# Queries projected behind keys and values, attention filled with the pointwise and output projections, distance-1 sums copied by ScalarE

**Profile.** How to read it: one execution, slowest core, us unless ns; L and a number is a source line. 1 busy time by engine, 2 the same in 40 slices (tenths; PEclk the granted TensorE clock), 3 DMA queues, 4 the chain that set the end, 5 groups by cost and what they waited for, 6 DMA issues and landing times.

```text
span 1622.8 us, 27923 instructions; the slowest of 8 cores (1606.9 to 1622.8 us)
## 1 busy us (share of the span) xinstructions
PE 1543.7 (95%) x10572; PEld 772.9 (48%) x10572; DVE 625.9 (39%) x859; ACT 622.5 (38%) x927; POOL 280.1 (17%) x180
## 2 busy tenths in 40 slices
PE   2999999999999999999999999989999997989999
PEld 0444444444445555555444444445555554434444
DVE  2413223413411343333450001467788877321211
ACT  2541542453331022212466312058888887300000
POOL 1012440341302322442000000002222221100000
PEclk8999999999999999999999999999999999989999
DMA  9782344134141343335267831155555448796554
GB/s 244 139 217 68 108 137 143 43 127 143 47 83 36 67 100 84 63 76 94 61 156 159 175 54 39 65 140 118 123 122 123 110 101 198 178 267 172 188 156 130
DMA packets 171393, 196.90 MB, mean 121 GB/s; under 512 B 112384, under 2 KB 132864, under 8 KB 165248
## 3 DMA queue, kind: packets, MB, share of 16 engines
q1 hardware_dynamic: 163344, 155.27, 33.2%
q0 software_dynamic: 7920, 39.85, 15.9%
HBM read 180.86 MB, written 54.07 MB: 145 GB/s over the span
## 4 chain that ended last, share of the span: by engine, by line
PE 88%; ACT 4%; DMA 3%; DVE 2%; issue 2%; SPq 0%; ACTq 0%; DVEq 0%
PE PP L604 14%; PE PP L638 14%; PE PP L445 14%; PE PP L425 14%; PE PP L1200 11%; PE PP L935 7%; PE PP L1041 4%; PE PP L686 3%; ACT pt L1113 3%; PE PP L1005 3%; DMA xr<-xres 2%; PE PP L618 1%; DMA xp<-xT 1%; DVE pt L1153 1%; PE PP L434 1%
## 5 line engine op out<-in xcount | busy, mean ns | idle before, releaser
L425 PE MATMUL PP<-hT,wk 128*128 128x512 bf16 x1024 | 235.5, 384 | 6.8 <-DVE hT L408 6.8
L604 PE MATMUL PP<-hT,ring 128*128 128x416 bf16 x1280 | 229.1, 339 | 0.0
L445 PE MATMUL PP<-wv,hT 128*128 128x512 bf16 x1024 | 223.5, 379 | 0.0
L638 PE MATMUL PP<-hT,ring 128*128 128x512 bf16 x1024 | 221.5, 379 | 0.0
L1113 ACT ACTIVATE pt<-PP 128x1024 bf16<-128x1024 f32 x192 | 188.1, 1019 | 80.6 <-PE PP L1005 80.2
L1200 PE MATMUL PP<-wo,mix 128*128 128x512 bf16 x928 | 202.8, 382 | 8.1 <-DVE ot L1210 8.1
L604 PEld LDWEIGHTS PP<-hT,ring 128*128 128x128 bf16 x1280 | 125.1, 98 | 100.9
L425 PEld LDWEIGHTS PP<-hT,wk 128*128 128x128 bf16 x1024 | 100.9, 99 | 132.7 <-issue 14.9
L445 PEld LDWEIGHTS PP<-wv,hT 128*128 128x128 bf16 x1024 | 100.1, 98 | 122.9 <-issue 3.4
L638 PEld LDWEIGHTS PP<-hT,ring 128*128 128x128 bf16 x1024 | 100.2, 98 | 120.8
L1153 DVE TENSOR_TENSOR pt<-pt,masks 128x1024 bf16<-128x1024 bf16 x192 | 138.7, 737 | 42.0 <-ACT pt L1113 41.3
(11 more groups left out here) (92 smaller groups left out, 1494.3 us busy)
## 6 DMA issues: line engine op xcount, KB each, us to landing
xp<-xT SPq DMA_DIRECT2D x28, 1024.0 KB, 12.9
ring<-wsm POOLq DMA_DIRECT2D x40, 512.0 KB, 8.1
xr<-xres SPq DMA_DIRECT2D x64, 256.0 KB, 3.5
out<-ot SPq DMA_DIRECT2D x64, 256.0 KB, 2.2
kT_s<-kTo SPq DMA_DIRECT2D x16, 512.0 KB, 2.9
v_s<-vst SPq DMA_DIRECT2D x32, 256.0 KB, 3.5
kT<-kT_s SPq DMA_DIRECT2D x8, 1024.0 KB, 9.4
vcl<-v_s SPq DMA_DIRECT2D x32, 256.0 KB, 4.5
```

Source lines behind the costliest of these rows:

```text
L425: m = e.matmul(bank(KB[hp % 4]), lhsT=wk[hp][:, c, :], rhs=hT[:, c, (k % 4) * 512:(k % 4) * 512 + 512], start=(c == 0), stop=(c == 15))
L445: m = e.matmul(bank(6 + cb), lhsT=hT[:, c, t0:t0 + 128], rhs=wv[cb][:, c, :], start=(c == 0), stop=(c == 15))
L604: m = e.matmul(bank(b + n % 2)[:, 0:CH], lhsT=w[:, ck, :], rhs=hT[:, ck, CH * k:CH * k + CH], start=(ck == 0), stop=(ck == 15))
L638: m = e.matmul(bank(g), lhsT=w[:, ck, :], rhs=hT[:, ck, g * 512:g * 512 + 512], start=(ck == 0), stop=(ck == 15))
```

**Old kernel.**

- median of 3 runs: 1623.55 us
- span of the profiled execution, slowest core: 1622.8 us
- spans of the 8 cores: 1606.9 to 1622.8 us
- busy TensorE, VectorE, ScalarE, GpSimd: 95%, 39%, 38%, 17%
- first S matmul of attention, end of the last O: 1063.1 us, 1394.4 us
- output projection behind attention: 1394.4 us to the end
- busy in 1070 to 1394 us: PE, ACT, DVE: 289.0, 261.2, 254.5 of 324 us

**Computes.**

```python
h = rms_norm(x, norm_g)
z = h @ w_in
a_val, a_glu, a_gate, q, k, v, b_gate = jnp.split(z, SPLIT_POINTS, axis=-1)   # 1024 columns each

u = a_val * jax.nn.sigmoid(a_glu)
u = causal_depthwise_conv(u, conv_w, conv_b)                 # 31 taps
u = jax.nn.silu(layer_norm(u, conv_norm_g, conv_norm_b))
u = u @ conv_pw_w + conv_pw_b                                # pointwise projection
y_a = u * jax.nn.silu(a_gate)

q = rms_norm(q.reshape(bsz, s, N_HEADS, HEAD_DIM), q_norm_g)
k = rms_norm(k.reshape(bsz, s, N_HEADS, HEAD_DIM), k_norm_g)
v = v.reshape(bsz, s, N_HEADS, HEAD_DIM)
# (window, dilation) = (128, 1), (512, 4), (2048, 16); outputs mixed by softmax denominators
o = dilated_attention_mixture(q, k, v).astype(x.dtype)
y_b = o.reshape(bsz, s, ATTN_WIDTH) * jax.nn.silu(b_gate)

y = jnp.concatenate([y_a, y_b], axis=-1) @ w_out
return x + y
```

**Modification.**

- The 32 query blocks are projected right behind the last values, by the code of the keys (`pe_qs` and its parts), and stored to memory; each head pair's queries are loaded back with its keys. Their weights go over those of the keys.
- The pointwise projection (256 matmuls) and the convolution half of the output projection for three of four column blocks (384 matmuls) are done inside attention, 4 matmuls a step in the first 64 steps and 3 a step after, between S and O. VectorE adds `x` to each partial output, and it goes to memory (`part_s`, f32).
- Behind attention, 128 matmuls of the convolution half and 512 of the attention half are left. The partial outputs (or `x`) are loaded 20 blocks ahead, from ScalarE's queue behind attention; output tiles lie in pieces of 256 columns.
- The bank pair of distance 1 is copied to `acc` by ScalarE; the last product of the attention half goes from VectorE to GpSimd, straight to its place in SBUF. The round trip of `mix` through memory is gone.

```diff
+        load_ring(0)
+        for hp in range(8):
+            e.wait_ge(*T.at("kproj", (7, hp)))
+            e.dma_start(out=wk[hp][:], in_=wsm[24 + hp]).then_inc(*T.dma(f"wk{hp}", 1))
+        for n in range(1, 4):
...
+            if hp in (1, 2):
+                s = 2 * hp - 2
+                e.wait_ge(*T.at("pw", 8 * s + 7))
+                load_wo(e, s, s, 0)
             if hp:
                 gate_inverse(e, hp - 1, 2)
+                mix_b(e, hp - 1, 2)
                 gate_inverse(e, hp - 1, 3)
+                mix_b(e, hp - 1, 3)
...
+            if hp == 1:
+                e.wait_ge(*T.at("pw", 15))
+                load_wo(e, 1, 1, 0)
...
+        e.wait_ge(*T.at("part", 47))
+        load_wo(e, 2, 0, 8)
+        for i in (1, 2):
+            e.wait_ge(*T.at("oproj", 15))
+            load_wo(e, 2 - i, i, 8)
...
+    def mix_b(e, hp, g):
...
+        e.tensor_tensor(out=MB(hp)[:, 512 * g:512 * g + 512], in0=tot_of(hp, g)[0][:], in1=lnr[g % 2][:], op=ALU.mult
+                        ).then_inc(*T.up("mixb", (hp, g)))
...
+    def pe_qs(e):
+        for j in range(32):
+            hp, g = j // 4, j % 4
+            if g == 0:
+                e.wait_ge(*T.at(f"wk{hp}", 1))
+            e.wait_ge(*T.at("kTo", (7, j + 4) if j < 4 else ("q", j - 4)))
+            for c in range(16):
+                m = e.matmul(bank(KB[j % 4]), lhsT=wk[hp][:, c, :], rhs=hT[:, c, g * 512:g * 512 + 512], start=(c == 0), stop=(c == 15))
+            m.then_inc(*T.up("kproj", ("q", j)))
+            if j:
+                pe_qnorm(e, j - 1)
+
+    def pe_qnorm(e, j):
+        e.wait_ge(*T.at("ksq", ("q", j)))
+        e.wait_ge(*T.at("kln", ("q", j - 1) if j else (7, 7)))
+        e.matmul(bank(3), lhsT=onesbd, rhs=ksq[j % 2][:], start=True, stop=True).then_inc(*T.up("knorm", ("q", j)))
+
+    def act_qs(e):
+        for j in range(33):
+            if j < 32:
+                e.wait_ge(*T.at("kproj", ("q", j)))
+                e.wait_ge(*T.at("knorm", ("q", j - 2) if j >= 2 else (7, j + 6)))
+                e.activation(out=ksq[j % 2][:], in_=bank(KB[j % 4]), func=AF.Square).then_inc(*T.up("ksq", ("q", j)))
+            if j:
+                act_qfinish(e, j - 1)
+
+    def act_qfinish(e, j):
...
+    def dve_qs(e):
+        perm = lambda a: a.rearrange("p (j b) -> p b j", b=4)
+        for j in range(32):
+            hp, g = j // 4, j % 4
+            if g == 0:
+                e.wait_ge(*T.at(f"kst{hp % 2}", 7 if hp < 2 else ("q", hp - 2)))
+            e.wait_ge(*T.at("krs", ("q", j)))
+            e.scalar_tensor_tensor(out=kTo[hp % 2][:, g, :].rearrange("p (b j) -> p b j", b=4), in0=perm(bank(KB[j % 4])),
+                                   scalar=qkg[:, 0:1], in1=perm(kln[j % 2][:]), op0=ALU.mult, op1=ALU.mult
+                                   ).then_inc(*T.up("kTo", ("q", j)))
+
...
+            if it == 24 * 7 + 11:
+                e.wait_ge(*T.at("S", 24 * 7 + 7))
+                e.wait_ge(*T.at("O", 24 * 6 + 7))
+                for n in range(10):
+                    sp_xr(e, n)
...
+    FT = [(3, tt) for tt in range(16)] + [(cb, tt) for cb in range(3) for tt in range(16)]
+
+    def sp_xr(e, n):
+        cb, tt = FT[n]
...
+        e.dma_start(out=xrf[n % 20][:], in_=src).then_inc(*T.dma(f"xf{n % 20}", n))
+
+    def pair(a):
+        return a.rearrange("p (a n) -> p a n", a=2)
+
...
+    def part_at(n):
+        return 64 + (8 * n + 7) // 3 + 2
+
+    def sp_part(e, n):
+        if n == 0:
+            sp_parx(e, 0)
+            sp_parx(e, 1)
+        e.wait_ge(*T.at("pot", n))
+        if n + 2 < 48:
+            sp_parx(e, n + 2)
+        e.dma_start(out=pair(part_s[n]), in_=ot[n % 4]).then_inc(*T.dma(f"ost{n % 4}", ("p", n)))
+
+    def sp_parx(e, n):
+        e.dma_start(out=xr[n % 2][:], in_=rows(xres, n // 16, n % 16)).then_inc(*T.dma(f"xr{n % 2}", n))
+
+    def pe_fill(e, a, b):
+
+        for m in range(a, b):
+            n, c = m // 8, m % 8
+            if n < 32:
+                g, co = n // 8, n % 8
...
+                if c == 0:
+                    e.wait_ge(*T.at(*(("ya", n - 2) if n >= 2 else ("sum", n))))
+                x = e.matmul(bank(6 + n % 2), lhsT=pww[:, c, co * 128:co * 128 + 128], rhs=scm[c][:, g], start=(c == 0), stop=(c == 7))
+                if c == 7:
+                    x.then_inc(*T.up("pw", n))
...
+                x = e.matmul(bank(6 + n % 2), lhsT=sga[c][:, tt // 4, 128 * (tt % 4):128 * (tt % 4) + 128], rhs=woa[cb][:, c, :],
+                             start=(c == 0), stop=(c == 7))
+                if c == 7:
+                    x.then_inc(*T.up("part", n))
+
+    def fill_end(it):
+        return 4 * it + 4 if it < 64 else 256 + 3 * (it - 63)
+
...
+        if n < 32:
+            g, co = n // 8, n % 8
+            e.wait_ge(*T.at("pw", n))
+            if g == 0:
+                e.wait_ge(*T.at("gact", (8 + co, 3)))
+            e.scalar_tensor_tensor(out=sga[co][:, g], in0=bank(6 + n % 2), scalar=pwb[:, co:co + 1], in1=sga[co][:, g], op0=ALU.add,
...
+            e.wait_ge(*T.at("part", n))
+            e.wait_ge(*T.at(f"xr{n % 2}", n))
+            if n >= 4:
+                e.wait_ge(*T.at(f"ost{n % 4}", ("p", n - 4)))
+            e.tensor_tensor(out=ot[n % 4], in0=pair(bank(6 + n % 2)), in1=pair(xr[n % 2][:]), op=ALU.add).then_inc(*T.up("pot", n))
...
-            if GAP[it]:
-                j, k = GAP[it]
-                pe_q(e, j, 8 * k, 8 * k + 8)
-            if it - 24 * 7 in OUT2:
-                pe_out2(e, OUT2.index(it - 24 * 7))
+                pe_fill(e, fill_end(it - 1) if it else 0, fill_end(it))
...
+            n = it - 2
+            if 0 <= n < NIT and closes(n) and unit(n)[0] == 0:
+                x = unit(n)[2]
+                e.wait_ge(*T.at("O", n))
+                if n >= 24:
+                    e.wait_ge(*T.at("oev", (24 * (n // 24) - 1, 1)))
+                for h in range(2):
+                    a = acc[h][:, :, :, x - 2:x + 2, :].rearrange("p g b k a -> p (g b) k a")
+                    e.copy(out=a, in_=bank(4 + h).rearrange("p (k r a) -> p r k a", k=4, a=8)).then_inc(*T.up("acev", (n, h)))
...
+                if kind:
+                    e.wait_ge(*T.at("O", n))
+                    if i == 31:
+                        e.wait_ge(*T.at("mixc", 0))
+                    elif i >= 3:
+                        e.wait_ge(*T.at("mixb", divmod(i - 3, 4)))
+                    e.wait_ge(*T.at("acev", (24 * (n // 24) + 7, 1)))
+                    for h in range(2):
                         e.tensor_tensor(out=tot_of(n // 24, g)[h][:], in0=bank(4 + h), in1=acc[h][:, g].rearrange("p b m a -> p (b m a)"),
                                         op=ALU.add).then_inc(*T.up("oev", (n, h)))
...
+        def part_a(n):
+            cb, tt = FT[n]
+            for c in range(8):
+                e.matmul(bank((n + 6) % 8), lhsT=sga[c][:, tt // 4, 128 * (tt % 4):128 * (tt % 4) + 128], rhs=woa[0][:, c, :],
+                         start=(c == 0), stop=False)
+
+        def part_b(n, c0, c1):
+            cb, tt = FT[n]
+            for c in range(c0, c1):
+                m = e.matmul(bank((n + 6) % 8), lhsT=MB(c)[:, 128 * tt:128 * tt + 128], rhs=woa[WB[cb]][:, c, :],
+                             start=(cb != 3 and c == 0), stop=(c == 7))
+            if c1 == 8:
+                m.then_inc(*T.up("oproj", n))
+
+        e.wait_ge(*T.at("wo0", (3, 0)))
+        e.wait_ge(*T.at("pot", 46))
+        part_a(0)
+        e.wait_ge(*T.at("pot", 47))
+        part_a(1)
+        e.wait_ge(*T.at("exp", 191))
+        for n in range(2, 6):
+            part_a(n)
+        e.wait_ge(*T.at("wo1", (3, 8)))
+        e.wait_ge(*T.at("mixb", (6, 3)))
+        for n in range(6):
+            part_b(n, 0, 7)
+        for n in range(6):
+            e.wait_ge(*T.at("mixc", n // 4))
+            part_b(n, 7, 8)
+        for n in range(6, 64):
...
+            if n < 8:
+                e.wait_ge(*T.at("oev", (191, 1)))
+            else:
                 e.wait_ge(*T.at("ot", n - 8))
...
+            if cb == 3:
+                part_a(n)
+                e.wait_ge(*T.at("mixc", tt // 4))
+            elif tt == 0:
+                e.wait_ge(*T.at(f"wo{WB[cb]}", (cb, 8)))
+            part_b(n, 0, 8)
...
+            e.wait_ge(*T.at(f"ost{n % 4}", n - 4 if n >= 4 else ("p", 44 + n)))
+            e.tensor_tensor(out=ot[n % 4], in0=pair(bank((n + 6) % 8)), in1=pair(xrf[n % 20][:]), op=ALU.add).then_inc(*T.up("ot", n))
...
+        for n in range(10, 64):
+            if n >= 20:
+                e.wait_ge(*T.at("ot", n - 20))
+            sp_xr(e, n)
```

More of the change, by code:

```diff
@@ L56 @@
 RING = [(n, c) for c in range(8) for n in ("glu", "val")] + [("bg", c) for c in range(8)] + \
-       [("gate", c) for c in range(8)] + [("q", c) for c in range(8)]
+       [("gate", c) for c in range(8)]
 RI = {x: n for n, x in enumerate(RING)}
@@ L183, in build_once @@
[L183 to L186, removed]
+    pos[0] = R1
+    mixa = sb("mixa", [128, 8, 2, 4, 512], BF16)
```

(192 more changed lines are left out.)

199 lines of the change are left out of this document (50 added, 149 removed).

**Outcome.** Slower: a run takes 1.8% more time than it did.

The kernel after takes 1658.5 us (median of 5 runs, 1651.9 to 1914.8) against 1625.7 us before; the ratio is 1.0185, with a 95% interval of 1.0162 to 1.0209, about 30 us. The profiled execution has a span of 1650.0 us on its slowest core, beside 1622.8 us before.

| | before | after | difference | forecast |
|---|---|---|---|---|
| until the first scores | 1063.1 us | 1110.8 us | +47.7 | +45 |
| attention | 331.3 us | 396.1 us | +64.8 | +18 |
| output projection behind it | 228.4 us | 143.1 us | -85.3 | -85 |
| span | 1622.8 us | 1650.0 us | +27.2 | -22 |

A forecast was written before the change was run, and what follows sets the result against it. TensorE was taken to bound the kernel everywhere but in attention, where no engine is full. Outside attention -40 us, attention +18 (349 us), sum -22: 1602 us, between 1578 and 1627; chance 0.77 faster, 0.10 level, 0.13 slower.

The forecast's parts named there:

- The matmuls only move: Outside attention: query matmuls and norms add 101 us in front, pointwise ones leave (-56); behind, 640 matmuls stay of 994 (-78).
- The idle time behind attention: In the 44 us behind attention, most of TensorE's 7 us of idling should go.
- A step without filling: In attention: 0.90 us a step, 173 us for 192; with 640 fills at 0.22 us TensorE needs 314 us.
- ScalarE's copies and exp: At 32 distance-1 groups in attention: 2.3 us on ScalarE against 1.7 us of TensorE work, losing 0.6 each, 20 us.
- The sums of the other patterns and late masks: In attention, these stay on VectorE and cost about 15 us more.
- VectorE, with 80 evictions of filling: VectorE, relieved of query products and copies but taking 80 evictions, shouldn't bound; no time given.
- The way to the other side: Full ScalarE round per distance-1 handover, attention 365 us; last 48 output blocks DMA bound, 15 us more; about 1633 us.

**Why the prediction was wrong.**

The forecast was 1602 us for the change against 1623.6 before; it measured 1.0185 times the kernel before, about 30 us slower, outside the range of 1578 to 1627 us.

**The main cause.** In attention TensorE may not add the next products with the values (O) until a full pair of PSUM banks has been emptied; such a step is called a handover here. With the distance-1 sums copied by ScalarE, its in-order queue put a wait for O, two copies and in 14 of 32 cases an Ln and an Exp in front of the exp that the next scores need. The time from one step's scores to the next was 3.60 us in 14 places and 2.36 us in as many, where 1.65 or 1.87 was the work. Putting only the copies back on VectorE brought the ratio from 1.0185 to 1.0067 (19 us), and moving only the Ln and Exp by one step, with the copies left on ScalarE, brought it to 1.0074 (18 us). The second cause is that the filling, 640 independent matmuls for TensorE, was spread evenly, 3 or 4 a step, so that it no longer covered the time in which banks are emptied; in groups of 8 in the steps in which that happens, with the copies on VectorE, it brought the ratio from 1.0067 to 0.9997 (11 us). The copy itself is even a little faster on ScalarE, 0.59 us against 0.68 on VectorE; what stands behind it in the queue decided. The trace before the change had a sign of this: in 13 places the scores waited 0.69 us for an exp that stood behind an Ln and an Exp of the query norms in ScalarE's queue (L957 and L959; L1113 are the exps of the scores). One of them:

```profile
1133.44 0.60 ACT L957 ACTIVATE qln<-PP 128x512 f32<-128x512 f32 x1
1134.13 0.63 ACT L959 ACTIVATE qln<-qln 128x512 f32<-128x512 f32 x1
1134.66 1.92 ACT L1113 ACTIVATE pt<-PP 128x1024 bf16<-128x1024 f32 x2
1135.81 0.42 PE L1005 MATMUL PP<-qb,kT 64*128 64x128 bf16 x8 [0.69 <-ACT pt L1113]
```

**Point by point.** Attention was forecast at 349 us and took 396 us. Two terms of that sum failed by about 17 us each: the handovers of the distance-1 sums, and the price of the filling.

- The matmuls only move: +45 us in front of attention, -85 behind it. Right within 3 us: +47.7 and -85.3 us. The idle time behind attention went as said.
- A step without filling is 0.90 us and a fill 0.22, so that TensorE needs 314 us in attention. This step failed, by 17 us. A group of fills costs 0.10 us on top of 0.216 a matmul, however short; 192 groups in place of 54 make the unhindered steps 1.87 us (64 of them) and 1.65 us (128), 331 us in all. That is already the 331.3 us of attention before.
- ScalarE's copies and exp take 2.3 us against 1.7 us of TensorE's work, which loses 0.6 us at each of 32 handovers, 20 us. (Its own figures, two copies of 0.6 us and an exp of 1.02 us, add up to 2.2.) This is the step behind the main cause, and it failed by 17 us as well. The wait was named rightly, and in the 18 handovers without Ln and Exp it cost the 0.6 us forecast, on average. In the other 14 it cost 1.9 us, because the Ln and Exp that fall into the same steps from the second head pair on, as they did before the change, were left out of the sum. From the step times: 0.45 us at four handovers of the first head pair; 1.73 and 0.49 us, twice each, in the two that follow; 1.95 and 0.71 us, twice each, in the other five: 1.8 + 8.9 + 26.6 = 37 us.
- The sums of the other patterns and late masks, forecast at 15 us, cost 17.7 and 1.0 us. Near enough, but the forecast took no note that the kernel before paid only 4.2 us for the sums, by having chunks of eight matmuls where banks were drained. It saw the filling as volume, not as cover.
- The rest, 396 - 331 - 37 - 19 = 9 us, had no term in the forecast. The start and end of attention, late loads and stretches at the lower clock lie in it; it isn't split further.
- VectorE, with 80 evictions of filling, shouldn't bound. Right for this kernel: it was busy 61% of attention, TensorE waited 1.0 us for a mask, and it became faster with the copies on VectorE.
- The way to the other side was told as a handover that costs a full ScalarE round in each group, with attention at 365 us, and a DMA-bound end, 15 us more: 1633 us. Its first half is what happened, at 396 us instead of 365; its second half did not: the DMA share rose to 0.97 between 1560 and 1600 us, but TensorE was busy for 38.9 of these 40. The chance of 0.13 for slower was too low for a term priced from the copies and an exp alone, where the queue also holds an Ln and an Exp.

**Where the expected gain went.** It can be had in part: with groups of 8, copies on VectorE and the loads of `x` for the partial outputs left out, the kernel took 1602.3 us (ratio 0.9865). That this is the forecast's own 1602 us is chance: this kernel has other handovers and other filling, and does less. What those loads cost depends on the rest: 21 us there, and 1.0185 against 1.0165, no difference beyond the uncertainty, in the change as it was. That an earlier load, with the traffic kept, would win the same wasn't tried.

**What to carry to other kernels.**

When work moves to another engine, write down that engine's whole queue between the event it waits for and the operation that the critical engine needs next, for the worst step of the loop and not the mean one: here 1.2 us of copies cost 1.95 us where an Ln and Exp fell into the same step. Filling for TensorE is worth most in the steps in which it would wait, and in few long groups; count groups as well as matmuls. A low busy share of all engines (here 61 to 86%) says that a chain of waits has room to be cut, but also that each new link in an in-order queue can make the chain longer.

**What the runs showed of the hardware.**

- A group of 512-column matmuls put between the small ones of attention costs about 0.10 us beside 0.216 us a matmul: three take 0.75 us to the next small matmul, eight take 1.83. Which end of the group it comes from wasn't looked at.
- A mask product on VectorE takes 0.69 us, but 1.27 us when a GpSimd product of two f32 tiles runs beside it (GpSimd from 1307.17 to 1308.44 us, the mask from 1307.73 to 1309.00); its mean in attention went from 746 ns before to 828. The Trainium skill, in "SBUF — State Buffer", section "Who interferes with whom", says that a VectorE instruction with two SBUF inputs contends with a GpSimd instruction that reads SBUF; by the same page of the Trainium skill, section "Summary: rules for kernel authors", the second one to issue is blocked until the first finishes. The trace agrees: of the 36 mask products that stand alone in the timeline and began while such a GpSimd product ran, 35 ended 0.54 to 0.56 us after it, wherever they had begun, and took 0.83 to 1.76 us. TensorE waited only 1.0 us for a mask in all of this attention.
- After 4 us in which TensorE was busy for 0.88 us its granted clock was 0.51 for the next 5 us, the lower of its two levels (1.2 of 2.4 GHz), and eight matmuls took 3.59 us, where 1.9 is usual. A late load of 256 KB was thus paid for twice. (This and the next are from the kernel with groups of 8 and the copies on VectorE.)
- A DMA issue can hold its queue: one that mostly takes 0.35 us took 4.04 us, while the DMA share was 1.02 (1285 to 1294 us), and the load it issued came 2.71 us late for VectorE.
